# Index products of a sparse attention with full 128 by 128 stationaries

## The chip, the cores and the metric

The kernel runs on one core of a Trainium2 chip. The metric is device time in microseconds (us) of one execution of the whole program. A core has TensorE (PE, with PEld for its weight loads), VectorE (DVE), ScalarE (ACT), GpSimd (POOL) and SyncE (SP), which here issues the weight transfers. Each engine runs its own list of instructions in order, and they wait for each other by semaphores.

## What is computed

One layer of a streaming encoder for two request groups that share weights: a prompt of 256 tokens and a sample of 64 tokens with a past of 256. The layer has a combined input projection, three branches (an mLSTM memory, a sparse attention, a cross-attention into 256 memory tokens), a gated merge, an output projection and a convolutional feed-forward part. All inputs are fp32. The change touches the indexer of the sparse attention, which scores every key for every query with 8 index heads of 64 features and one shared index key:

```python
def dsa_block(q, qi, wi, qpos, k_all, v_all, ki_all, topk):
    ...
    logits = jnp.einsum('bqhd,bsd->bqhs', qi.astype(f32), ki_all.astype(f32)) * (I_DH ** -0.5)
    score = jnp.einsum('bqhs,bqh->bqs', jax.nn.relu(logits), wi.astype(f32)) * (I_HEADS ** -0.5)
    score = jnp.where(admissible[None], score, NEG)
    _, idx = lax.top_k(score, topk)
    ...
```

For the prompt the keys are its own 256 tokens; for the sample they are the 256 of the cache and the 64 new ones.

## The kernel before, and what sets the order of work

Features lie on partitions and tokens run along the free dimension (T = 320: 256 prompt tokens, then 64 sample tokens). The weights stream in units of 128x1024 through a ring of four slots: SP loads `w_raw`, ACT rounds it to `w_hi` (L945), DVE subtracts to get `w_lo` (L1349), and PE computes each output tile of 128 columns as three products per 128 rows of input (L554 to L556: hi by hi, hi by lo, lo by hi). ACT and DVE prepare a unit two units ahead (`LEAD`). `tile_x` is one such output tile: two units, 48 products. Small attention products of one phase are put between the tiles of a later one, written out by hand in each engine's own list.

The phase of the change is the loop over nine input tiles, `for t in range(9)`, once in each engine's list. Tile 0 holds gate rows and the index key, tiles 1 to 4 hold the index query with two heads each, tiles 5 and 6 the attention key, tiles 7 and 8 the value.

- The index key is copied twice from PSUM by DVE at t = 0 (L1570, L1571), to partitions 0 to 63 and 64 to 127 of `ki2`. The key is then rotated: DVE swaps partitions (L1560, `swap`), POOL multiplies and adds (L2012 to L2018, `rope`; semaphore `b_rp`).
- The index query `iqT[:, n, :]` holds head 2n on partitions 0 to 63 and head 2n + 1 on 64 to 127. It is copied by ACT (L1074), swapped by DVE and rotated by POOL.
- The cached index key `kic` is loaded twice by POOL (L1998), once for each half of the partitions.
- The index products stand behind tiles t = 5 to 8 on PE (L691 to L703, through the helper `mm`, so that all show as L593): for each head of the pair two prompt products (query of 128 tokens as the stationary, 128 and 256 keys moving), then for each head two sample products (query of 64 tokens, 256 cached and 64 new keys moving). The stationaries cover 64 partitions, half of the array's rows. ACT takes the relu of the logits (L1060, L1065), DVE adds them up with the index weights (`accs`).
- At t = 2 DVE swaps the second query pair and computes `m_rows` (L1498 to L1501); at t = 3 `b_rows`, the scans of L1508, and at t = 4 `a_rows`. PE transposes those rows behind tile 5 and the gate rows (`ifw`) behind tile 4 (`turn`, shown as L590).
- POOL, before its part in this phase, stores and loads for the memory attention; its load of the next head's cache waits for PE (`k_load`, L1948).

An fp32 product shows in the trace as two passes of PE, each with its own weight load.

Of the kernel before, what the change touches and what calls it, by code (L numbers as in the profile page):

```python
# [26 lines left out]
P = 128  # L27
D = 2048
TP, TS = 256, 64
T = TP + TS  # L30
PAST = 256
SS = PAST + TS
CH = 64
# [42 lines left out]
KEYS = P + TP  # L76
# [112 lines left out]
def layer(nc, a, o):  # L189

    with ExitStack() as ctx:
# [12 lines left out]
        def at(name, off, shape, dt=F32):  # L204
            size = int(np.prod(shape)) * 4
            assert off + size <= END, name
            return nc.alloc_sbuf_tensor_at(name, [P] + shape, dt, offset=BASE + off)
# [72 lines left out]
        msk = wb("mask_bias", [KEYS + SS])  # L280

        rb = Region(R_BB, R_K)
        iqT = rb("index_qT", [4, T])
        ki2 = rb("index_kT", [T])
        kic = rb("index_kT_cache", [PAST])
        c_p = at("c_probs", rb.off, [3, NMEM])
        rlp = rb("relu_prompt", [2, KEYS])
        c_pT = at("c_probsT", rb.off, [2, T])
# [1 line left out]
        xr = rb("gate_rows", [2, XW])  # L290
        ra = Region(R_BA, R_BB)
        vraw = ra("vT_raw", [2, T])
        ifw = ra("if_iw_raw", [T])
        fsh = ra("f_shifted", [T])
        rt = ra("rope_swapped", [2, T])
# [58 lines left out]
        G, M = psum[0:2], psum[2:8]  # L354
# [3 lines left out]
        def sem(name):  # L358
            return ctx.enter_context(nc.semaphore(name))


        tables_in, cache_in, gains_in, ident_in, rows_in = (sem(n) for n in ("tables_in", "cache_in", "gains_in", "identity_in",
                                                                             "rows_in"))
# [11 lines left out]
        sums, variances, roots = sem("sums"), sem("variances"), sem("roots")  # L375
        n_x, n_hi, n_lo = sem("norm_x"), sem("norm_hi"), sem("norm_lo")
        c_pad, a_pad = sem("c_q_padding"), sem("a_padding")
        hT_in, hT_rest = sem("hT_in"), sem("hT_rest")
        c_kf, c_ck, c_cv, c_mvn, c_ko, c_vo = (sem("c_" + n) for n in (
            "k_features", "cache_k", "cache_v", "v_tokens", "k_out", "v_out"))  # L380
# [2 lines left out]
        b_vx, b_gx, b_v, b_if, b_iw, b_sw, b_rp, b_kio, b_vo = (  # L383
            sem("b_" + n) for n in ("v_transposed", "gates_transposed", "v_tokens", "if_rows",
                                    "index_w", "swapped", "roped", "k_out", "v_out"))
        i_lg, i_relu, i_acc = (sem("i_" + n) for n in ("logits", "relu", "score"))
# [148 lines left out]
        def _(pe):  # L535
# [56 lines left out]
            def mm(out, lhsT, rhs, first=True, last=True):  # L592
                return pe.matmul(out, lhsT, rhs, start=first, stop=last)  # L593
# [78 lines left out]
            for t in range(9):  # L672
                tile_x(pl, t, 2 * t, c0=CH if 1 <= t < 5 else 0)
                for name, h in C_SLOTS.get(2 * CHD + t, ()):
                    stages[name](h)
                if t == 4:
                    pe.wait_ge(c_lo, 2 * CHD + 2)
                    pe.wait_ge(cache_in, 64)
                    pe.wait_ge(b_if, 1)
                    for u in range(3):  # L680
                        n = P if u < 2 else TS
                        last = turn(M[2][0:n, u * 32:u * 32 + 32], ifw[0:32, u * P:u * P + n])
                    last.then_inc(b_gx, 1)
                if t == 5:
                    pe.wait_ge(g_a, 1)
                    for u in range(3):
                        n = P if u < 2 else TS
                        turn(M[1][0:n, 32 + u * MH:32 + u * MH + MH], mrow[0:MH, u * P:u * P + n])
                        last = turn(M[1][0:n, u * MH:u * MH + MH], arow[0:MH, u * P:u * P + n])
                    last.then_inc(b_gx, 1)  # L690
                if t >= 5:  # L691
                    n = t - 5
                    pe.wait_ge(b_rp, n + 2)
                    if n:
                        pe.wait_ge(i_relu, 4 * n)
                    for e in range(2):
                        q = 64 * e
                        mm(M[3 + e][:, 0:P], iqT[q:q + 64, n, 0:P], ki2[q:q + 64, 0:P])
                        mm(M[3 + e][:, P:KEYS], iqT[q:q + 64, n, P:TP], ki2[q:q + 64, 0:TP]).then_inc(i_lg, 1)
                    for e in range(2):  # L700
                        q, b = 64 * e, M[(5, 0)[e]]
                        mm(b[0:TS, 0:PAST], iqT[q:q + 64, n, TP:T], kic[q:q + 64, :])
                        mm(b[0:TS, PAST:SS], iqT[q:q + 64, n, TP:T], ki2[q:q + 64, TP:T]).then_inc(i_lg, 1)  # L703


            def head(i, e):
# [168 lines left out]
            for g in range(GROUPS):  # L875
# [6 lines left out]
                for part in range(2):  # L882
                    for e in range(2):
                        b = pl.bank(e)
# [451 lines left out]
        def _(dve):  # L1336
# [158 lines left out]
            def m_rows():  # L1495
                dve.wait_ge(g_l, 1)
                dve.wait_ge(g_0, 1)
                own.did(dve.scalar_tensor_tensor(lf[0:MH, :], g_f[0:MH, :], 0.0, g_1[0:MH, :], ALU.min, ALU.subtract))  # L1498
                own.settle()
                own.did(dve.tensor_tensor_scan(mrow[0:MH, 0:TP], lf[0:MH, 0:TP], g_i[0:MH, 0:TP], 0.0, ALU.add, ALU.max))  # L1500
                own.did(dve.tensor_tensor_scan(mrow[0:MH, TP:T], lf[0:MH, TP:T], g_i[0:MH, TP:T], mcol[0:MH, 0:1],  # L1501
                                               ALU.add, ALU.max))
# [61 lines left out]
            for t in range(9):  # L1564
                split(pl, 2 * t, 2 * t + 1)
                b = pl.bank(t)
                if t == 0:
                    dve.wait_ge(w_used, pl.through(1))
                    own.did(dve.tensor_copy(ifw[0:32, :], G[b][0:32, 0:T]))
                    dve.tensor_copy(ki2[64:P, :], G[b][64:P, 0:T])  # L1570
                    own.did(dve.tensor_copy(ki2[0:64, :], G[b][64:P, 0:T]))  # L1571
                    own.settle()
                    dve.sem_inc(bank_read[b], 1)
                    dve.sem_inc(b_if, 1)
                    dve.stream_shuffle(fsh[0:32, :], ifw[0:32, :], SHIFT8).then_inc(g_f8, 1)
                    swap(0, [rt[:, 0, :]], [ki2[:, :]], SWAP64)
                for name, h in C_SLOTS.get(2 * CHD + t, ()):
                    stages[name](h)
                if 2 <= t < 6:
                    n = t - 2  # L1580
                    dve.wait_ge(bank_read[pl.bank(n + 1)], pl.bank_read(n + 1))
                    swap(n + 1, [rt[:, (n + 1) % 2, CH:T]], [iqT[:, n, CH:T]], SWAP64)
                if t == 2:
                    m_rows()
                if t == 3:
                    b_rows()
                if t == 4:
                    a_rows()
                if t == 5:
                    dve.wait_ge(b_gx, 1)  # L1590
                    dve.tensor_scalar(iw[:, 0:2, :], M[2][:, 0:64].rearrange("p (u c) -> p u c", u=2)[:, :, 16:24],
                                      IH ** -0.5, None, ALU.mult)
                    own.did(dve.tensor_scalar(iw[0:TS, 2, :], M[2][0:TS, 80:88], IH ** -0.5, None, ALU.mult))
                    own.settle()
                    dve.sem_inc(b_iw, 1)
                    x_rows()
                if t == 6:
                    dve.wait_ge(b_gx, 2)
                    dve.tensor_copy(acol[:, 0:2, :], M[1][:, 0:2 * MH].rearrange("p (u c) -> p u c", u=2))
                    dve.tensor_copy(acol[0:TS, 2, :], M[1][0:TS, 2 * MH:3 * MH]).then_inc(b_iw, 1)  # L1600
                if 6 <= t < 8:
                    j = t - 6
                    r = rt[0:32, (j + 5) % 2, :]
                    dve.wait_ge(bank_read[pl.bank(j + 5)], pl.bank_read(j + 5))
                    swap(j + 5, [r[:, 0:TP], r[:, TP:T]], [kTp[0:32, j, :], kTs[0:32, j, PAST:SS]], SWAP128)
                if t >= 7:
                    read_tile(pl, t, 2 * t + 1, vraw[:, t - 7, :])
                if t >= 5:
                    accs(t - 5)
# [133 lines left out]
            for t in range(AH):  # L1743
                i, e = t // 2, t % 2
# [183 lines left out]
            for n in range(1, len(Y_BATCHES), 2):  # L1928
                u, q = Y_BATCHES[n]
# [10 lines left out]
        def _(pool):  # L1940
# [53 lines left out]
            plc = place(U_C, T_C)  # L1994
            pool.wait_ge(c_mvn, CHD)
            pool.wait_ge(c_kf, CHD)
            for n in range(2):
                pool.dma_start(kic[64 * n:64 * n + 64, :], a["cache_dsa_kidxT"]).then_inc(cache_in, 16)  # L1998
            for h in range(1, CHD):
                k_load(h)  # L2000
                v_load(h)
# [64 lines left out]
            pool.wait_ge(b_rp, 7)  # L2066
            pool.dma_start(o["p_k"], kTp[:, :, :]).then_inc(b_kio, 16)
            pool.dma_start(o["s_k"], kTs[:, :, PAST:SS]).then_inc(b_kio, 16)
            pool.dma_start(o["kidx"], ki2[0:64, :]).then_inc(b_kio, 16)
            with pool.Fori(0, MH // 2 - 1) as i:  # L2070
                for e in range(2):
                    a_store(i * 2 + e)
# [2 lines left out]
            for t in range(AH):  # L2075
                i, e = t // 2, t % 2
# [92 lines left out]
```

## Time and profile before

| | |
|---|---|
| median of 3 runs | 2142.07 us (2141.74 to 2142.34) |
| profiled execution | 2141.76 us, of which the span of the trace is 2140.1 us |
| busy share of the span | PE 100%, PEld 99%, DVE 57%, ACT 42%, POOL 5% |
| mean granted clock of TensorE | 0.999 |
| chain that ended last | PE 99% |

The span is the time from the first to the last instruction. "Busy" is the share of it in which an engine runs something. Matmuls are pipelined, so PE's records overlap; the distance between their starts says what a pass costs, and not its recorded length. The chain is followed back from the last instruction, at each step to what released it. In a timeline, neighbouring instructions of one kind are merged into one row, with their start, the time from the first start to the last end, and their number (x8). "64*128" ahead of a shape is the stationary: rows by columns of the array. A shape behind it belongs to the first of the merged ones.

### The profile page before, as it was taken

To read this page: it belongs to the slowest core of one execution; us is meant where nothing else is said; L and a number is where in the kernel's file an instruction comes from. 1 tells how busy PE (TensorE), PEld (TensorE's weight loads), DVE (VectorE), ACT (ScalarE), POOL (GpSimd) and SP (SyncE) were. 2 spreads that over 40 slices of the span, in tenths; PEclk is the share of its full clock that TensorE was granted. 3 is DMA by queue.
4 is the path that set the end of the run, shared out by engine and by line. 5 is a ranking of instruction groups with operands and counts; after the bars stand their busy time and mean duration, and the time that the engine had idled before them with its cause. 6 is when DMAs were issued, how large, how long until landed. Compare 5 with 4: busy or idle time off the path is not lost.

```text
span 2140.1 us, 39914 instructions
## 1 busy us (share of the span) xinstructions
PE 2130.2 (100%) x14565; PEld 2114.1 (99%) x14565; DVE 1216.6 (57%) x1921; ACT 905.5 (42%) x1519; POOL 106.6 (5%) x158
## 2 busy tenths in 40 slices
PE   9999999999999999999999999999999999999998
PEld 8999999999999999999999999999999999999998
DVE  7746645445644444444445666656665666656675
ACT  6434433334433333333333544444444444444455
POOL 2202301002200000000000000000000000000000
PEclk9999999999999999999999999999999999999999
DMA  8654444444344444444454444454444444454443
GB/s 312 220 171 129 151 150 152 147 148 130 100 150 156 146 149 148 156 140 156 150 196 149 146 152 142 140 166 145 151 137 155 155 147 138 149 164 147 147 139 130
DMA packets 96752, 329.42 MB, mean 154 GB/s; under 512 B 11656, under 2 KB 19976, under 8 KB 96528
## 3 DMA queue, kind: packets, MB, share of 16 engines
q1 hardware_dynamic: 92768, 315.44, 45.2%
q0 software_dynamic: 3456, 9.49, 1.6%
q10 hardware_dynamic: 432, 3.15, 0.4%
q8 instruction: 68, 1.11, 0.2%
q14 instruction: 28, 0.23, 0.0%
HBM read 321.30 MB, written 6.73 MB: 153 GB/s over the span
## 4 chain that ended last, share of the span: by engine, by line
PE 99%; DMA 0%; DVE 0%; ACT 0%; SPq 0%; issue 0%; DVEq 0%; ACTq 0%
PE bank L554 30%; PE bank L556 30%; PE bank L555 30%; PE bank L593 3%; PE bank L590 1%; PE bank L584 1%; PE bank L585 1%; PE bank L573 1%; PE bank L586 1%; PE bank L575 1%; PE bank L574 1%; PE bank L896 1%; PE bank L894 1%; PE bank L895 1%; DMA w_raw<-in_w_mem 0%; DVE w_lo L1349 0%
## 5 line engine op out<-in xcount | busy, mean ns | idle before, releaser
L554 PE MATMUL bank<-xn_hi,w_hi 128*128 128x320 f32 (+1 forms) x3088 | 957.5, 310 | 0.0
L556 PE MATMUL bank<-xn_hi,w_lo 128*128 128x320 f32 (+1 forms) x3088 | 952.5, 308 | 0.0
L555 PE MATMUL bank<-xn_lo,w_hi 128*128 128x320 f32 (+1 forms) x3088 | 952.4, 308 | 0.0
L1349 DVE TENSOR_TENSOR w_lo<-w_raw,w_hi 128x1024 fp32r<-128x1024 f32 x625 | 745.6, 1229 | 335.2 <-ACT w_hi L945 333.2
L945 ACT CAST w_hi<-w_raw 128x1024 fp32r<-128x1024 f32 x625 | 631.6, 1047 | 185.8 <-PE bank L556 154.4
L554 PEld LDWEIGHTS bank<-xn_hi,w_hi 128*128 128x128 f32 x3088 | 580.1, 188 | 0.8
L555 PEld LDWEIGHTS bank<-xn_lo,w_hi 128*128 128x128 f32 x3088 | 580.1, 188 | 0.5
L556 PEld LDWEIGHTS bank<-xn_hi,w_lo 128*128 128x128 f32 x3088 | 579.9, 188 | 0.0
L556 PE MATMUL bank<-y_hi,w_lo 128*128 128x320 f32 x616 | 189.9, 308 | 0.0
L555 PE MATMUL bank<-y_lo,w_hi 128*128 128x320 f32 x616 | 189.9, 308 | 0.0
L554 PE MATMUL bank<-y_hi,w_hi 128*128 128x320 f32 x616 | 189.9, 308 | 0.0
L1265 ACT ACTIVATE conv<-u_ext,conv_cols 128x322 f32<-128x322 f32 x88 | 58.0, 659 | 249.5 <-DVE u_ext L1843 249.5
L554 PE MATMUL bank<-branch_hi,w_hi 128*128 128x320 f32 x384 | 118.9, 310 | 0.4 <-DVE branch_lo L1739 0.4
L555 PE MATMUL bank<-branch_lo,w_hi 128*128 128x320 f32 x384 | 118.7, 309 | 0.0
L556 PE MATMUL bank<-branch_hi,w_lo 128*128 128x320 f32 x384 | 118.7, 309 | 0.0
L556 PEld LDWEIGHTS bank<-y_hi,w_lo 128*128 128x128 f32 x616 | 115.6, 188 | 0.0
L554 PEld LDWEIGHTS bank<-y_hi,w_hi 128*128 128x128 f32 x616 | 115.6, 188 | 0.0
L555 PEld LDWEIGHTS bank<-y_lo,w_hi 128*128 128x128 f32 x616 | 115.6, 188 | 0.0
L1806 DVE TENSOR_TENSOR hT<-hT,bank 128x320 f32 (+1 forms) x80 | 39.0, 487 | 131.0 <-PE bank L556 131.0
L952 ACT ACTIVATE gate_tanh<-bank 128x320 f32<-128x320 f32 x48 | 21.0, 437 | 201.8 <-PE bank L556 201.8
L1847 DVE SCALAR_TENSOR_TENSOR conv<-u_ext,conv_cols,conv 128x322 f32<-128x322 f32 x88 | 48.8, 555 | 91.3 <-ACT conv L1265 91.3
L1842 DVE TENSOR_TENSOR u_ext<-bank,ffn_norm_var 128x256 f32<-128x256 f32 x88 | 37.4, 425 | 84.6 <-PE bank L556 83.1
(330 smaller groups left out, 2005.9 us busy)
## 6 DMA issues: line engine op xcount, KB each, us to landing
w_raw<-in_w_in SPq DMA_DIRECT2D x210, 512.0 KB, 3.8
w_raw<-in_w_up SPq DMA_DIRECT2D x176, 512.0 KB, 4.0
w_raw<-in_w_down SPq DMA_DIRECT2D x64, 512.0 KB, 3.6
w_raw<-in_w_branch SPq DMA_DIRECT2D x48, 512.0 KB, 3.4
w_raw<-in_w_out SPq DMA_DIRECT2D x32, 512.0 KB, 4.0
w_raw<-in_w_mem SPq DMA_DIRECT2D x31, 512.0 KB, 5.4
w_raw<-in_w_down SPq DMA_DIRECT2D x64, 192.0 KB, 3.2
xT<-in_xT SPq DMA_DIRECT2D x4, 640.0 KB, 9.2
```

The source lines that it names most:

```text
L554: pe.matmul(out, h, hi[:, k0 + k, c0:n], start=un == 0 and k == 0, stop=False)
L555: pe.matmul(out, h, lo[:, k0 + k, c0:n], start=False, stop=False)
L556: last = pe.matmul(out, l, hi[:, k0 + k, c0:n], start=False, stop=un == len(units) - 1 and k == nk - 1)
L573: pe.matmul(out, h[:, k, c], mhi[:, k_, :], start=k_ == 0 and e == 0, stop=False)
L574: pe.matmul(out, h[:, k, c], mlo[:, k_, :], start=False, stop=False)
L593: return pe.matmul(out, lhsT, rhs, start=first, stop=last)
L945: act.copy(whi[:, pl.slot(j), :, :], raw[:, pl.slot(j), :, :]).then_inc(w_hi, 1)
L1265: act.activation(cbuf[:, e, 0:T + 2], ext[:, e, 2:E2], ACT.Identity, scale=ccols[:, 2, ds(col, 1)], bias=ccols[:, 3, ds(col, 1)]).then_inc ...
L1349: dve.tensor_tensor(wlo[:, pl.slot(j), :, :], raw[:, pl.slot(j), :, :], f32(whi[:, pl.slot(j), :, :]), ALU.subtract).then_inc(w_lo, 1)
L1806: dve.tensor_tensor(hT[:, k, :], hT[:, k, :], G[b][:, 0:T], ALU.add).then_inc(bank_read[b], 1)
L1842: dve.tensor_tensor(ext[:, e, 2:2 + TP], G[b][:, 0:TP], fnv[:, 2, 0:TP], ALU.mult)
L1847: own.did(dve.scalar_tensor_tensor(c, ext[:, e, 1:T + 3], ccols[:, 1, ds(col, 1)], c, ALU.mult, ALU.add))
```

## The change

The key is kept twice in a tile `kz` of two halves: half 0 holds the key on partitions 0 to 63 and zeros on 64 to 127, half 1 the other way round. The same is done for the cached key in `kic`. The stationary is then the whole index query, both heads on 128 partitions, and the zeros of the moving operand take out the head that isn't wanted. For the sample the query is read 128 columns wide: 64 of the sample, and the 64 behind them, which are zeros (the first columns of the next pair, or a new padding behind the last). The unrotated key keeps its own tile `ki2`, now in another region; DVE copies it into the two halves of `kz` at t = 2, behind a wait for its rotation and for the zeros. POOL writes the zeros ahead of the loads of the cached key. PE waits for the copies. The number of index products and the moving columns stay as they are.

```diff
@@ -280,9 +280,10 @@
         rb = Region(R_BB, R_K)
-        iqT = rb("index_qT", [4, T])
-        ki2 = rb("index_kT", [T])
-        kic = rb("index_kT_cache", [PAST])
+        iq_all = rb("index_qT", [4 * T + CH])
+        iqT = iq_all[:, 0:4 * T].rearrange("p (n t) -> p n t", n=4)
+        kz = rb("index_kT_halves", [2, T])
+        kic = rb("index_kT_cache_halves", [2, PAST])
...
         vraw = ra("vT_raw", [2, T])
+        ki2 = ra("index_kT", [T])
...
@@ -691,16 +694,16 @@
                     pe.wait_ge(b_rp, n + 2)
+                    pe.wait_ge(i_kz, 1)
                     if n:
                         pe.wait_ge(i_relu, 4 * n)
                     for e in range(2):
-                        q = 64 * e
-                        mm(M[3 + e][:, 0:P], iqT[q:q + 64, n, 0:P], ki2[q:q + 64, 0:P])
-                        mm(M[3 + e][:, P:KEYS], iqT[q:q + 64, n, P:TP], ki2[q:q + 64, 0:TP]).then_inc(i_lg, 1)
+                        mm(M[3 + e][:, 0:P], iqT[:, n, 0:P], kz[:, e, 0:P])
+                        mm(M[3 + e][:, P:KEYS], iqT[:, n, P:TP], kz[:, e, 0:TP]).then_inc(i_lg, 1)
                     for e in range(2):
-                        q, b = 64 * e, M[(5, 0)[e]]
-                        mm(b[0:TS, 0:PAST], iqT[q:q + 64, n, TP:T], kic[q:q + 64, :])
-                        mm(b[0:TS, PAST:SS], iqT[q:q + 64, n, TP:T], ki2[q:q + 64, TP:T]).then_inc(i_lg, 1)
+                        b, q = M[(5, 0)[e]], iq_all[:, n * T + TP:n * T + TP + P]
+                        mm(b[:, 0:PAST], q, kic[:, e, :])
+                        mm(b[:, PAST:SS], q, kz[:, e, TP:T]).then_inc(i_lg, 1)
...
@@ -1581,6 +1584,10 @@
                 if t == 2:
+                    dve.wait_ge(b_rp, 1)
+                    dve.wait_ge(i_zero, 1)
+                    dve.tensor_copy(kz[0:64, 0, :], ki2[0:64, :])
+                    dve.tensor_copy(kz[64:P, 1, :], ki2[64:P, :]).then_inc(i_kz, 1)
                     m_rows()
@@ -1994,8 +2001,12 @@
             pool.wait_ge(c_mvn, CHD)
             pool.wait_ge(c_kf, CHD)
+            pool.memset(kz[:, :, :], 0.0)
+            pool.memset(iq_all[:, 4 * T:4 * T + CH], 0.0)
+            pool.memset(kic[:, :, :], 0.0).then_inc(i_zero, 1)
+            pool.wait_ge(i_zero, 1)
             for n in range(2):
-                pool.dma_start(kic[64 * n:64 * n + 64, :], a["cache_dsa_kidxT"]).then_inc(cache_in, 16)
+                pool.dma_start(kic[64 * n:64 * n + 64, n, :], a["cache_dsa_kidxT"]).then_inc(cache_in, 16)
...
-            pool.dma_start(o["kidx"], ki2[0:64, :]).then_inc(b_kio, 16)
+            pool.dma_start(o["kidx"], kz[0:64, 0, :]).then_inc(b_kio, 16)
```

## Rows read from the trace of the kernel before

**Rows 1.** The page: granted clock in 40 slices, chain that ended last.
```profile
PEclk9999999999999999999999999999999999999999
...
PE 99%; DMA 0%; DVE 0%; ACT 0%; SPq 0%; issue 0%; DVEq 0%; ACTq 0%
```

**Rows 2.** Waits of PE: us in total, times, longest us (the longest one).
```profile
PE bank L647 <- DVE zeros L1433: 2.1, 1, 2.1
```

**Rows 3.** Timeline of PE, index stage t = 6: start us, us, instruction.
```profile
227.02 0.31 PE L554 MATMUL bank<-xn_hi,w_hi 128*128 128x320 f32 x1
...
227.31 0.31 PE L556 MATMUL bank<-xn_hi,w_lo 128*128 128x320 f32 x1
227.55 0.93 PE L593 MATMUL bank<-index_kT,index_qT 64*128 64x128 f32 x8
228.41 0.66 PE L593 MATMUL bank<-index_kT_cache,index_qT 64*64 64x256 f32 x4
...
229.11 0.42 PE L554 MATMUL bank<-xn_hi,w_hi 128*128 128x320 f32 x1
229.37 0.31 PE L555 MATMUL bank<-xn_lo,w_hi 128*128 128x320 f32 x1
```

**Rows 4.** Timeline of PE's weight loads, the same stage.
```profile
228.41 0.20 PEld L593 LDWEIGHTS bank<-index_kT_cache,index_qT 64*64 64x64 f32 x4 [0.33 <-issue]
```

**Rows 5.** Timeline of PE, first attention score stage: prompt products, then the sample's.
```profile
522.94 1.48 PE L593 MATMUL bank<-kT_prompt,q_prompt 128*128 128x128 f32 x8
524.25 0.70 PE L593 MATMUL bank<-kT_sample,q_sample 128*128 128x320 f32 x2
```

**Rows 6.** Timeline of PE, value stage of the memory attention, second block.
```profile
140.61 1.08 PE L593 MATMUL bank<-c_probsT,mem_v_tokens 128*128 128x256 f32 x4
141.53 0.55 PE L593 MATMUL bank<-c_probsT,cache_mem_v_head 128*128 128x64 f32 x4
141.92 0.43 PE L593 MATMUL bank<-mem_k_features,c_q_features 128*128 128x256 f32 x1
```

**Rows 7.** Timeline of PE, first score stage of the memory attention.
```profile
121.89 0.31 PE L556 MATMUL bank<-xn_hi,w_lo 128*128 128x320 f32 x1
122.03 1.89 PE L593 MATMUL bank<-mem_k_features,c_q_features 128*128 128x256 f32 x8
123.76 1.03 PE L593 MATMUL bank<-cache_mem_kT,c_q_features 128*128 128x256 f32 x4
...
124.77 0.30 PE L555 MATMUL bank<-xn_lo,w_hi 128*128 128x320 f32 x1
```

**Rows 8.** Timeline of PE, index stage t = 5.
```profile
218.75 0.93 PE L593 MATMUL bank<-index_kT,index_qT 64*128 64x128 f32 x8
...
220.56 0.31 PE L555 MATMUL bank<-xn_lo,w_hi 128*128 128x320 f32 x1
```

**Rows 9.** Line L1710: durations ns min/median/max, first and last start us.
```profile
L1710 DVE COPY mask_bias<-mask_bias x1: 321/321/321, 497.1 to 497.1; 64x320 f32<-64x320 f32 x1
```

**Rows 10.** Timeline of DVE from t = 2 on.
```profile
200.60 0.46 DVE L1498 SCALAR_TENSOR_TENSOR log_f<-gate_f,gate_tmp 8x320 f32<-8x320 f32 x1
...
203.50 1.21 DVE L1349 TENSOR_TENSOR w_lo<-w_raw,w_hi 128x1024 fp32r<-128x1024 f32 x1
...
208.52 1.58 DVE L1349 TENSOR_TENSOR w_lo<-w_raw,w_hi 128x1024 fp32r<-128x1024 f32 x1
```

**Rows 11.** Timeline of PE, first pass of input tile 5.
```profile
211.11 0.41 PE L554 MATMUL bank<-xn_hi,w_hi 128*128 128x320 f32 x1
```

**Rows 12.** Timeline of POOL: a cache load, and rotations of the index query.
```profile
125.08 0.57 POOL L1948 DMA_DIRECT2D cache_mem_kT<-in_cache_mem_kT  x1 [20.81 <-PE bank L593]
...
200.79 0.88 POOL L2012 TENSOR_TENSOR rope_swapped<-rope_swapped,shape_consts 128x256 f32<-128x256 f32 x1 [13.84 <-DVE rope_swapped L1560]
201.63 3.67 POOL L2014 TENSOR_TENSOR index_qT<-index_qT,shape_consts 128x256 f32<-128x256 f32 x1
...
208.23 0.79 POOL L2018 TENSOR_TENSOR index_qT<-index_qT,rope_swapped 128x256 f32<-128x256 f32 x1
```

**Rows 13.** Timeline of POOL, a memset.
```profile
237.83 0.41 POOL L2059 MEMSET a_features<- 128x384 f32 x1
```

## What the change should do to the time

> **What bounds the kernel now.** I read the page first [rows 1]: TensorE (PE) is 99% of the chain that ended last, at nine tenths or more of the full clock (the 2.4 GHz level) in every slice. Then the waits of PE alone [rows 2]: there are three, the longest 2.1 us, before its first product; the other two are of 0.5 us or less, and none is near the index products. So the time is the sum of what PE issues. An edit counts by what it adds to PE's own sequence, or if it starves PE of weights (`w_lo` from VectorE, DVE) or of an operand. Work on DVE, ACT and GpSimd (POOL) counts at nothing while it stays ahead of PE. So the order is: the PE timeline of an index stage, PE timelines of full-array work with the same column counts, and last DVE and POOL where the two new copies go.
>
> **PE, the index stage as it is.** There are four such stages, after input tiles t = 5 to 8. Stage t = 6 [rows 3]: the tile's last pass starts at 227.31, the second pass of the next tile at 229.37 (I measure to the second, since the first is stretched). In plain running two passes take 0.29 (227.02 to 227.31). So the stage costs 229.37 - 227.31 - 0.29 = 1.77 us. An fp32 product shows as two passes, each with a weight load. The eight passes of the four prompt products (64 rows, 128 columns; moving 128 and 256) lie between 227.55 and 228.41: 0.86 us. Inside the 1.77 are three costs of changing array shape: the first index pass starts 0.24 after the last tile pass, where 0.15 is usual; weight loading stands for 0.33 us before the 64x64 loads [rows 4]; and the first pass behind the stage takes 0.26 to the next, 0.11 more than usual.
>
> **PE, the same columns on the full array.** The attention score stage [rows 5] has four fp32 128x128 products with exactly the prompt's column counts (128, 256, 128, 256): eight passes from 522.94 to 524.25, 1.31 us. Against 0.86 this says that the two heads' products now run side by side: head e = 0 sits on partitions 0 to 63, e = 1 on 64 to 127, and eight passes take two thirds of what they would one after another. Full stationaries occupy all rows, zeros included, and queue up. The Trainium skill, "TensorEngine Tiling (Array Packing)", section Key Properties, has both sides of this: different tiles can run weight loads and matmuls in parallel, and a change of tiling mode drains the engine. The first rule speaks against the change, the second for it; the rows weigh them at 1.31 against 0.86 for the prompt part.
>
> For the sample part there will be, for each head, a product of 256 and one of 64 moving columns, both with a 128x128 stationary. The memory attention's value stage has that mix twice per block [rows 6]: four passes of 256 and four of 64 columns from 140.61 to 141.92, 1.31 us, counting the later pass that the loads of the short ones hold back. In the changed kernel they alternate by head, but the counts are these: 1.31 us for both heads. Together 2.62 us.
>
> Does a full-array stage also pay for its way in and out? The memory scores [rows 7]: 124.77 - 121.89 - 0.29 = 2.59 us for twelve passes of 256 columns, of which eight took 1.73 (122.03 to 123.76), 0.216 each; twelve are 2.59. Nothing is left for the edges. So 2.62 stands against 1.77: **+0.85 us for each of t = 6, 7 and 8, 2.55 us**.
>
> Stage t = 5 differs [rows 8]: small turns (8 rows) run right before it, so the way in from a small shape stays, paid in front of the first full pass (0.11 as above), and only the way out goes. Before: first index pass 218.75, second pass of the next tile 220.56, 1.81 us. After: 0.11 + 2.62 + 0.15 = 2.88. **+1.07 us.** Sum on PE: **+3.6 us**.
>
> The new wait of PE on the key halves costs nothing if it is met: four waits stand at the head of the memory scores, which start 0.15 after the tile's last pass as usual [rows 7]. The copies it waits for run near 201, the first index stage at 218.75: 17 us of cover. Everything on PE is queued behind that wait, so if it came late, the end would move by the whole delay.
>
> **DVE: two waits and two copies at t = 2.** They stand between the second swap and the `m_rows` operations of 200.60 [rows 10]. Both waits are met: POOL had been idle for 13.84 us before 200.79 [rows 12], so the key's rotation was over by 187, and the zeros are written before any of the memory attention. Price of a copy: the trace has one SBUF-to-SBUF fp32 copy of the same 64x320, 0.32 us [rows 9]. I take 0.64 for both, as the nearest row; ends 0.3 (the second copy starting under the first) and 2.4 (rival 1). DVE has next to no idle time from there past 211, so the delay runs on to each `w_lo`. The one that matters is the first half of tile 5: `w_lo` from 208.52 for 1.58 us, ready at 210.10, and PE starts tile 5 at 211.11 [rows 10, 11]. Margin 1.0 us. 0.64 fits: price 0; without that cover it would be up to 0.64. The scans and `arow` rows move back too; PE turns them only after tile 5, at 218. Moved with them are the later swaps, and so POOL's rotations, the first of which is wanted at 218.75 and is over some 12 us before.
>
> **POOL.** Three memsets (640, 64 and 512 columns) and a wait on them go ahead of the two loads of the cached index key. By the row 128x384 in 0.41 [rows 13], about 1.1 ns a column, they take 1.3 us. Queued behind are those two loads, wanted only by 210, and a load that waits for PE until 125.08 with 20.8 us of idle POOL [rows 12]. Price 0, under that idle; without it, still only 1.3 us on a queue that PE doesn't wait for. The index key's store reads another tile of the same size: 0. ACT reads the same columns of the logits; its last relu of a stage moves back by about the 0.85 by which PE's next tile moves too: 0.
>
> **Sum.** 2141.76 (profiled execution; span 2140.1 and 1.7 around it) + 3.6 = 2145.4. The median of the runs shown is 0.31 above the profiled one: **2145.7 us**, +0.17%. A measurement of this kernel can tell about 0.2%, 4.3 us, from no change; so the forecast is no change that counts, just inside the line. The mechanism's own bounds: +3.0, if alternation hides 0.15 us of the short passes' loads a stage; +4.4, if 0.2 a stage for changes of shape stays at the edges.
>
> **Rivals.**
> 1. *PE stalls for tile 5 behind the delayed DVE* (slower by over 0.2%). The copies meet POOL's rotation of 200.79, and the two engines disturb each other [rows 10, 12]: POOL's next operation took 3.67 us against 0.88 and 0.79, and the `w_lo` of 208.52, which met POOL's add of 208.23 to 209.02, took 1.58 against 1.21 for the one of 203.50. If a copy has to wait out two POOL operations of 0.88, the delay is 0.64 + 1.76 = 2.4 us; past the margin of 1.0 PE stands for 1.4. It decides from a delay of 1.65 on (0.65 of stall takes 2145.7 over 2146.35): 2146.4 to 2147.1. Against it: at 201.63 it was POOL that slowed. Chance 0.15.
> 2. *The change of shape is the larger cost.* Were the prompt's 0.86 us no gain of running side by side, full stationaries would leave the passes as they are, and the edges would go: 0.09 + 0.11 at three stages, 0.11 at the fourth, 0.7 us, so 2141.4 from the median of 2142.1. The skill's rule on drains alone would give this. Against it: full passes of equal columns took 1.31. Chance 0.08.
> 3. *Full stationaries cost more than the like rows show*, by 0.3 us a stage, because the wait at its head delays the early weight loads: 2146.9. Against it: rows 7. Chance 0.03. *Faster by over 0.2%*: nothing offers 4.3 us, as the four stages hold only 7.1. Chance 0.02.
>
> **How the numbers follow.** The forecast has 0.72, and 0.05 of that lies over the line of +4.3 us. Slower by over 0.2%: 0.05 + 0.15 + 0.03 = 0.23. Within 0.2%: 0.67 + 0.08 = 0.75. Faster: 0.02. The range goes from 2143.2, halfway between the lower bound (2145.1) and rival 2, to 2147.8, rival 1's 2147.1 with the 0.7 by which the upper bound lies over the forecast. It leaves out rival 2, the faster case and a few hundredths of the rest.
>
> **What would show it.** In the changed kernel's PE timeline an index stage should cost about 2.6 us, its eight prompt passes about 1.31, weight loading should not stand inside it, and the next tile's first pass should take 0.15, not 0.26. DVE should show two copies of some 0.3 us near 200.6, the `w_lo` for tile 5 about 0.6 later, and PE no new wait. The prediction is wrong if index passes still start in pairs, if a copy takes several times 0.3, or if PE waits for `w_lo` at 211.

## The result, and the profile after

The changed kernel took 2146.44 us (median of 14 runs, 2145.75 to 2147.13) against 2142.07 (14 runs, 2141.20 to 2142.89): +4.37 us, ratio 1.002 with a 95% interval of 1.0013 to 1.0027. So it is slower, and by about the 0.2% that counts as the line; that line lies inside the interval, so slower by more than 0.2% is not shown. The profiled execution took 2146.98 us with a span of 2144.9, at a mean granted clock of 0.999 as before.

The page of the changed kernel: the chain that ended last is PE's for 99%, as in [rows 1], and the clock row is the same.

```profile
PEclk9999999999999999999999999999999999999999
```

The PE timeline of the index stage t = 6, the counterpart of [rows 3]:

```profile
229.57 0.31 PE L559 MATMUL bank<-xn_hi,w_lo 128*128 128x320 f32 x1
229.72 1.47 PE L596 MATMUL bank<-index_kT_halves,index_qT 128*128 128x128 f32 x8
231.03 0.59 PE L596 MATMUL bank<-index_kT_cache_halves,index_qT 128*128 128x256 f32 x2
231.46 0.33 PE L596 MATMUL bank<-index_kT_halves,index_qT 128*128 128x64 f32 x2
231.63 0.65 PE L596 MATMUL bank<-index_kT_cache_halves,index_qT 128*128 128x256 f32 x2
232.12 0.33 PE L596 MATMUL bank<-index_kT_halves,index_qT 128*128 128x64 f32 x2
232.25 0.39 PE L557 MATMUL bank<-xn_hi,w_hi 128*128 128x320 f32 x1
232.49 0.30 PE L558 MATMUL bank<-xn_lo,w_hi 128*128 128x320 f32 x1
```

By the measure of the prediction the stage costs 232.49 - 229.57 - 0.29 = 2.63 us, against 1.77 before. The eight prompt passes take 231.03 - 229.72 = 1.31. The way in takes 0.15, as between two passes of the tile. On the way out the next tile's first pass still takes 232.49 - 232.25 = 0.24 to the next, where 0.15 is usual. The array is 128*128 on both sides there, so it isn't a change of shape; that the weight loads of the short passes hold it back, as in [rows 6], was not tested.

The waits of PE (us in total, times, longest), where [rows 2] showed the longest of three:

```profile
PE bank L650 <- DVE zeros L1436: 2.1, 1, 2.1
PE bank L576 <- DVE w_lo L1444: 1.8, 2, 1.3
...
PE bank L587 <- DVE w_lo L1352: 0.2, 1, 0.2
PE bank L557 <- DVE w_lo L1352: 0.2, 1, 0.2
```

The rows of L576 and L587 belong to the first 15 us of the program (the kernel before has one wait of 0.5 there). The last row is new: PE waits for the weights of an input tile. It isn't tile 5, as the first rival of the prediction had it, but tile 4. PE's timeline there, then DVE's from the second swap on (the counterpart of [rows 10]) and POOL's (of [rows 12]):

```profile
205.69 0.28 PE L559 MATMUL bank<-xn_hi,w_lo 128*128 128x256 f32 x1
206.13 0.35 PE L557 MATMUL bank<-xn_hi,w_hi 128*128 128x256 f32 x1 [0.15 <-DVE w_lo L1352]
206.32 0.28 PE L558 MATMUL bank<-xn_lo,w_hi 128*128 128x256 f32 x1
```

```profile
201.42 0.30 DVE L1589 COPY index_kT_halves<-index_kT 64x320 f32<-64x320 f32 x1
201.74 0.80 DVE L1590 COPY index_kT_halves<-index_kT 64x320 f32<-64x320 f32 x1
202.57 0.91 DVE L1501 SCALAR_TENSOR_TENSOR log_f<-gate_f,gate_tmp 8x320 f32<-8x320 f32 x1
203.51 1.11 DVE L1503 TENSOR_TENSOR_SCAN m_rows<-log_f,gate_i 8x256 f32<-8x256 f32 x1
...
204.79 1.19 DVE L1352 TENSOR_TENSOR w_lo<-w_raw,w_hi 128x1024 fp32r<-128x1024 f32 x1
...
210.72 2.36 DVE L1352 TENSOR_TENSOR w_lo<-w_raw,w_hi 128x1024 fp32r<-128x1024 f32 x2
```

```profile
201.61 0.74 POOL L2023 TENSOR_TENSOR rope_swapped<-rope_swapped,shape_consts 128x256 f32<-128x256 f32 x1 [13.84 <-DVE rope_swapped L1563]
202.32 0.82 POOL L2025 TENSOR_TENSOR index_qT<-index_qT,shape_consts 128x256 f32<-128x256 f32 x1
203.21 0.86 POOL L2029 TENSOR_TENSOR index_qT<-index_qT,rope_swapped 128x256 f32<-128x256 f32 x1
...
209.62 0.74 POOL L2029 TENSOR_TENSOR index_qT<-index_qT,rope_swapped 128x256 f32<-128x256 f32 x1
```

PE's first pass of tile 4 starts 0.44 after the tile before, where 0.12 is usual, and takes 0.19 to the next, where 0.12 is usual: 0.32 and 0.07 more, which is the 0.37 found below to 0.02.

On DVE the first copy takes 0.30 us. The second starts while POOL runs and takes 0.80, to 202.54, 0.2 past the end of POOL's first operation. The next operation takes 0.91 where it took 0.46 in [rows 10]. So POOL's operations took 0.74 to 0.86 and DVE paid: the reverse of [rows 12], where POOL took 3.67 us for one of them.

**Where the time went.** I lined up the last pass of each tile in the two traces and noted by how much the changed kernel was late. It was 0.83 us late after 15 us, 0.37 more from tile 4 on, 1.06 more after index stage t = 5, and 0.86 more after each of t = 6, 7 and 8, then constant to the end: 0.83 + 0.37 + 3.64 = 4.84, the difference of the spans. The first part arises where PE waits for the very first weights (the rows of L576 and L587 above); no edit is near it, and it is a matter of experiment 8. One more part lies outside the span: the runs of the changed kernel spend 2.05 us (2.00 to 2.08) there, those of the kernel before 1.78 (1.65 to 1.92, the 33 runs beside experiments 1 to 4).

### The profile page after: what moved, and what is told of

The parts are those of the page before. It is cut to its first block, busy times and chain, and to the rows that moved or that the text cites. A ratio compares the mean times of both kernels' runs of the same rounds, so it can differ in the third digit from the quotient of the medians.

```text
span 2144.9 us, 39921 instructions
## 1 busy us (share of the span) xinstructions
PE 2133.5 (99%) x14565; PEld 2118.7 (99%) x14565; DVE 1218.0 (57%) x1923; ACT 906.5 (42%) x1519; POOL 105.0 (5%) x161
## 3 DMA queue, kind: packets, MB, share of 16 engines
q8 instruction: 68, 1.11, 0.2%
## 4 chain that ended last, share of the span: by engine, by line
PE 99%; DVE 0%; DMA 0%; ACT 0%; issue 0%; SPq 0%; DVEq 0%; ACTq 0%
PE bank L557 30%; PE bank L558 29%; PE bank L559 29%; PE bank L596 3%; PE bank L593 1%; PE bank L587 1%; PE bank L588 1%; PE bank L576 1%; PE bank L589 1%; PE bank L578 1%; PE bank L577 1%; PE bank L897 1%; PE bank L899 1%; PE bank L898 1%; DMA w_raw<-in_w_mem 0%; DVE w_lo L1352 0%
```

## Experiments

All are compared with the kernel before on the same chip, by the runs' medians. The table gives for each the difference of the medians, then three parts: the index stages and the late start of tile 4, read from lining up the traces as above, and the time outside the span, the median over all runs of time minus span, against the kernel before beside it.

| | median - before | stages | tile 4 | outside the span | sum of parts |
|---|---|---|---|---|---|
| changed kernel, first result | +4.37 | 3.64 | 0.37 | 0.27 | 4.28 |
| 1 both heads on the same rows | +4.79 | 4.73 | 0 | 0.01 | 4.74 |
| 2 products on half the rows | +0.68 | 0 | 0.37 | 0.27 | 0.64 |
| 3 copies one tile earlier | +3.77 | 3.64 | 0 | 0.25 | 3.89 |
| 4 sample query padded, half rows | -0.12 | 0 | 0 | 0 | 0 |
| 5 copies done twice | +5.32 | 3.64 | 1.11 | 0.63 | 5.38 |
| 6 only the prompt's full | +2.53 | 1.98 | 0.37 | 0.26 | 2.61 |
| 7 only the sample's full | +2.94 | 2.45 | 0.38 | 0.26 | 3.09 |
| 8 changed kernel again | +4.26 | 3.64 | 0.37 | 0.24 | 4.25 |
| 9 two semaphores more | -0.19 | 0 | 0 | 0 | 0 |
| 10 two DVE copies more | -0.19 | 0 | 0 | 0 | 0 |
| 11 three memsets more | +0.17 | 0 | 0 | 0.28 | 0.28 |
| 12 one memset more | 0.00 | 0 | 0 | 0 | 0 |

The medians of one kernel scatter by some 0.2 us from set to set, and the sums of the parts agree with them within that. The intervals of the ratios are about 0.09% (1.9 us) to either side, so for the small differences the traces and the spans carry the argument, not the medians.

### 1. Is it the neighbour on the other rows?

In the kernel before, for both heads:

```diff
-                        q = 64 * e
+                        q = 0
...
-                        q, b = 64 * e, M[(5, 0)[e]]
+                        q, b = 0, M[(5, 0)[e]]
```

> The kernel before, with both heads' index products read from partitions 0 to 63 (the second head's scores are computed from the first head's query, so the output of the sparse attention differs). Stationaries, moving columns, passes and changes of array shape stay; only the partner on the other half of the rows is gone. Theory 'side by side': eight prompt passes take about 1.31 us instead of 0.86, the stage about 2.6 to 2.8 instead of 1.77, the whole +3.5 to +4.5 us against the kernel before, as the changed kernel. Rival 'a pass of 64 rows is cheaper by itself': the stage stays at 1.77 and the time at that of before.

Timeline of PE, stage t = 6:

```profile
228.80 0.31 PE L556 MATMUL bank<-xn_hi,w_lo 128*128 128x320 f32 x1
229.03 1.57 PE L593 MATMUL bank<-index_kT,index_qT 64*128 64x128 f32 x8
230.54 0.64 PE L593 MATMUL bank<-index_kT_cache,index_qT 64*64 64x256 f32 x2
231.02 0.27 PE L593 MATMUL bank<-index_kT,index_qT 64*64 64x64 f32 x2
231.14 0.59 PE L593 MATMUL bank<-index_kT_cache,index_qT 64*64 64x256 f32 x2
231.57 0.27 PE L593 MATMUL bank<-index_kT,index_qT 64*64 64x64 f32 x2
231.77 0.41 PE L554 MATMUL bank<-xn_hi,w_hi 128*128 128x320 f32 x1
232.03 0.31 PE L555 MATMUL bank<-xn_lo,w_hi 128*128 128x320 f32 x1
```

The stage costs 2.94 us: 1.17 more than the 1.77 of [rows 3], with the same number, shape and size of products. A pass on 64 rows isn't cheaper by itself; it is the partner on the other rows that makes the stage short. All three figures came out over what was expected: 1.51 us for the eight passes and not 1.31, a stage of 2.94 and not 2.6 to 2.8, +4.79 and not 3.5 to 4.5. The 1.31 was that of full passes; here a change of shape stands ahead of the eight and another behind. The sample rows show it too: four merged passes of 64x256 in [rows 3], since both heads' ran together, and here two and two. The kernel is even slower than the changed one, since it has lost the overlap and still changes shape: 2.94 - 2.63 = 0.3 us per stage. That is a net figure: the changes of shape cost this much more than the shorter weight loads of the 64-column stationaries save (experiment 4 has 0.1 for those loads with the heads side by side). The prediction quotes two rules from the Trainium skill, "TensorEngine Tiling (Array Packing)", section Key Properties, and the traces agree with both, with prices: 1.17 us a stage for running side by side, 0.3 net for the changes of mode. That a drain of the engine is what a change costs, no trace shows by itself.

### 2. What is left without the full stationaries

```diff
-                        mm(M[3 + e][:, 0:P], iqT[:, n, 0:P], kz[:, e, 0:P])
+                        q = slice(64 * e, 64 * e + 64)
+                        mm(M[3 + e][:, 0:P], iqT[q, n, 0:P], kz[q, e, 0:P])
...
-                        mm(b[:, 0:PAST], q, kic[:, e, :])
+                        mm(b[0:TS, 0:PAST], iqT[q, n, TP:T], kic[q, e, :])
```

> The changed kernel with its index products taken from 64-row slices of the same tiles, as before the change; zeros, copies and waits on VectorE and GpSimd stay. Theory: the 3.64 us of the four stages go, what is left against the kernel before is the stall in front of input tile 4, 0.3 to 0.4 us, PE's start of tile 4 about 0.31 late. Rival 'the rest of the measured +4.4 also comes from the copies and zeros' (0.8 us more at the program's start in the profile): +0.8 to +1.2 us against before.

+0.68 us, between the 0.3 to 0.4 of the theory and the 0.8 to 1.2 of the rival: both missed. The stages are those of the kernel before, tile 4 starts 0.37 us late, and 2.05 us lie outside the span. There was more than the theory has, but not where the rival looked for it: not at the start of the program, where PE is 0.23 late and not 0.8, but outside the span, which neither had thought of. So the full stationaries themselves are worth the 3.64 of the four stages and nothing else.

### 3. Copies where DVE is idle

```diff
-                if t == 2:
+                if t == 1:
                     dve.wait_ge(b_rp, 1)
                     dve.wait_ge(i_zero, 1)
                     dve.tensor_copy(kz[0:64, 0, :], ki2[0:64, :])
                     dve.tensor_copy(kz[64:P, 1, :], ki2[64:P, :]).then_inc(i_kz, 1)
+                if t == 2:
                     m_rows()
```

> The changed kernel with the two copies of the key, and the waits ahead of them, one tile earlier on VectorE (t = 1 instead of 2), where it has 3 us of idle time before the weights of the next tile. Theory: no copy runs beside a GpSimd rotation, both take 0.3 us, PE doesn't wait in front of tile 4, and the kernel is 0.4 us faster than the changed one (+3.6 to +4.0 against before). Rival: PE's wait in front of tile 4 is not from these copies, and stays at 0.3 us.

Timeline of DVE at t = 1:

```profile
192.13 0.31 DVE L1589 COPY index_kT_halves<-index_kT 64x320 f32<-64x320 f32 x1
192.46 0.32 DVE L1590 COPY index_kT_halves<-index_kT 64x320 f32<-64x320 f32 x1
195.18 2.36 DVE L1352 TENSOR_TENSOR w_lo<-w_raw,w_hi 128x1024 fp32r<-128x1024 f32 x2 [2.40 <-ACT w_hi L948]
```

Both copies take 0.3 us, the price of [rows 9], and DVE still idles 2.4 us behind them. PE doesn't wait before tile 4. The median is 3.77 over the kernel before, as expected. So the 0.37 came from where the copies stood. This is the best form of the change that was tried, and it still loses by what the stages cost.

### 4. One shape for the whole stage, on half the rows

In the kernel before:

```diff
-                        mm(b[0:TS, 0:PAST], iqT[q:q + 64, n, TP:T], kic[q:q + 64, :])
-                        mm(b[0:TS, PAST:SS], iqT[q:q + 64, n, TP:T], ki2[q:q + 64, TP:T]).then_inc(i_lg, 1)
+                        qs_ = iq_all[q:q + 64, n * T + TP:n * T + TP + P]
+                        mm(b[:, 0:PAST], qs_, kic[q:q + 64, :])
+                        mm(b[:, PAST:SS], qs_, ki2[q:q + 64, TP:T]).then_inc(i_lg, 1)
```

> The kernel before, with only the sample query padded to 128 columns, in 64-row stationaries, so the whole stage keeps one array shape (64 rows by 128 columns). Theory: the 0.33 us of standing weight loads inside the stage goes, while 64-column passes get longer loads; side by side the sample part takes 0.65 to 0.7 us from its first pass, the stage 1.55 to 1.75 us against 1.77, the whole -0.9 to 0 us. Rival 'a wider stationary costs its longer load in each pass': stage 1.9 us or more, +0.5 us.

```profile
227.11 0.31 PE L557 MATMUL bank<-xn_hi,w_lo 128*128 128x320 f32 x1
227.35 0.93 PE L594 MATMUL bank<-index_kT,index_qT 64*128 64x128 f32 x8
228.11 0.70 PE L594 MATMUL bank<-index_kT_cache,index_qT 64*128 64x256 f32 x4
228.54 0.44 PE L594 MATMUL bank<-index_kT,index_qT 64*128 64x64 f32 x4
228.91 0.41 PE L555 MATMUL bank<-xn_hi,w_hi 128*128 128x320 f32 x1
229.16 0.30 PE L556 MATMUL bank<-xn_lo,w_hi 128*128 128x320 f32 x1
```

The stage costs 229.16 - 227.11 - 0.29 = 1.76 us, the 1.77 of before and just over the 1.55 to 1.75 expected. The sample part begins 0.76 after the prompt's and not 0.86, so 0.1 is saved at the change of shape, though weight loading stood for 0.33 us there in [rows 4]: most of those 0.33 cost PE nothing. It then takes 0.80 and not 0.70, since the longer loads come with every short pass. A draw.

### 5. Twice the copies

```diff
+                    dve.tensor_copy(kd[0:64, 0, :], ki2[0:64, :])
+                    dve.tensor_copy(kd[64:P, 1, :], ki2[64:P, :])
                     dve.tensor_copy(kz[0:64, 0, :], ki2[0:64, :])
```

> The changed kernel with the two key copies on VectorE done twice, the first pair into a spare tile. Theory (the copies at t = 2 leave PE waiting for the weights of input tile 4, 0.37 us past a margin of 1.4): two more copies of 0.3 us, and up to 1 us more if each meets GpSimd, put PE's start of tile 4 0.6 to 1.7 us later still, and the kernel 0.6 to 1.7 us over the changed one. Rival (the late start of tile 4 comes from something else): as the changed kernel.

The four copies on DVE, two of POOL's three operations, and PE's start of tile 4:

```profile
200.48 0.30 DVE L1590 COPY index_kT_spare<-index_kT 64x320 f32<-64x320 f32 x1
200.80 0.80 DVE L1591 COPY index_kT_spare<-index_kT 64x320 f32<-64x320 f32 x1
201.62 0.76 DVE L1592 COPY index_kT_halves<-index_kT 64x320 f32<-64x320 f32 x1
202.39 0.81 DVE L1593 COPY index_kT_halves<-index_kT 64x320 f32<-64x320 f32 x1
```

```profile
200.67 0.74 POOL L2026 TENSOR_TENSOR rope_swapped<-rope_swapped,shape_consts 128x256 f32<-128x256 f32 x1 [13.84 <-DVE rope_swapped L1564]
...
202.28 0.74 POOL L2032 TENSOR_TENSOR index_qT<-index_qT,rope_swapped 128x256 f32<-128x256 f32 x1
```

```profile
205.92 0.36 PE L558 MATMUL bank<-xn_hi,w_hi 128*128 128x256 f32 x1 [0.89 <-DVE w_lo L1353]
```

Tile 4 is now 1.11 us late instead of 0.37, as the theory of the stall wants: 0.74 more, at the low end of what was expected. The three copies that meet POOL's three operations take 0.76 to 0.81 each, about the length of one POOL operation; the one that starts before POOL does takes 0.30.

### 6 and 7. One part of the stage at a time

The changed kernel with the sample's products (6) or the prompt's products (7) taken back to 64 rows, by the lines of experiment 2.

> The changed kernel with the sample's products back in 64-row, 64-column stationaries and only the prompt's full. From the rows: prompt part 1.31 us without a way in from another shape, sample part as before with a change of shape on both sides. Stage 2.0 to 2.2 us against 1.77 before and 2.62 after; over four stages +0.9 to +1.8 us, with the stall before tile 4 +1.3 to +2.2 against the kernel before.

> The changed kernel with the prompt's products back in 64-row stationaries and only the sample's full. Prompt part 0.86 us with its way in, sample part 1.31 with the way back to the full array in front: stage 2.3 to 2.4 us against 1.77; over four stages +2.1 to +2.6 us, with the stall +2.5 to +3.0 against the kernel before.

Stage t = 6 of 6, then of 7:

```profile
228.54 0.31 PE L559 MATMUL bank<-xn_hi,w_lo 128*128 128x320 f32 x1
...
230.09 0.66 PE L596 MATMUL bank<-index_kT_cache_halves,index_qT 64*64 64x256 f32 x4
...
231.04 0.31 PE L558 MATMUL bank<-xn_lo,w_hi 128*128 128x320 f32 x1
```

```profile
228.42 0.31 PE L559 MATMUL bank<-xn_hi,w_lo 128*128 128x320 f32 x1
...
229.52 0.70 PE L596 MATMUL bank<-index_kT_cache_halves,index_qT 128*128 128x256 f32 x2
...
231.08 0.31 PE L558 MATMUL bank<-xn_lo,w_hi 128*128 128x320 f32 x1
```

2.21 us and 2.37 us against 1.77: +0.44 and +0.60. Together 1.04, more than the 0.86 of both at once, since each half-way form has a change of shape in the middle that the changed kernel hasn't. In 6 the prompt part takes 230.09 - 228.54 = 1.55 from the tile's last pass, against 231.03 - 229.57 = 1.46 in the changed kernel; in 7 the sample part takes 231.08 - 229.52 = 1.56, against 232.49 - 231.03 = 1.46. The medians, +2.53 and +2.94, were over the expected range (up to 2.2) for 6 and inside for 7. For 6 that is the stage t = 6 at the upper end of its range, t = 5's 0.64, and the 0.26 outside the span, which I hadn't counted.

### 8. The changed kernel again

No edit.

> The changed kernel as it is, profiled and timed again. In the first profile PE was 0.83 us late after its first 15 us, which no edit explains. Theory: that offset differs from execution to execution (0 to 1 us), while the stages (3.64) and the start of tile 4 (0.37) come out the same to 0.05; the median is again 4.0 to 4.5 over the kernel before. Rival: the offset belongs to this kernel and is 0.8 again.

The offset after 15 us is 0.07 here, against 0.83. In all profiles together it runs from -0.32 (experiment 9, the kernel before with two unused semaphores) to 0.83. So it differs from execution to execution. The stages (1.06, 0.86, 0.86, 0.86) and tile 4 (0.37) came out the same. The median is +4.26.

### 9 to 12. What lies outside the span

In the kernel before: two unused semaphores (9); two copies into a spare tile on DVE at t = 1 (10); memsets of a spare tile on POOL, where the change has its own (11), and one of the same 640 columns (12).

```diff
+            pool.memset(zsp[:, 0:320], 0.0)
+            pool.memset(zsp[:, 320:384], 0.0)
+            pool.memset(zsp[:, 384:640], 0.0)
             for n in range(2):
                 pool.dma_start(kic[64 * n:64 * n + 64, :], a["cache_dsa_kidxT"]).then_inc(cache_in, 16)
```

> The kernel before with two more semaphores that nothing uses. The runs so far leave 1.78 us of the device time outside the span for the kernel before, and 2.03 to 2.05 for all kernels with the change's zeros, copies and two semaphores (2.42 with the copies doubled). Theory 'the semaphores': 2.05 outside the span here, the time 0.25 over before. Rival 'more instructions': 1.78, and the time of before.

> The kernel before with two more copies of the key on VectorE at t = 1, into a spare tile, where VectorE is idle. Theory 'VectorE's instructions' (doubling the copies added 0.37 us outside the span): span as before, 2.0 to 2.15 us outside it, the time 0.25 to 0.4 over before. Rival 'the semaphores' or 'GpSimd's memsets': 1.78 outside.

> The kernel before with three more memsets on GpSimd (320, 64 and 256 columns of a spare tile) ahead of the loads of the cached index key. Theory 'GpSimd's instructions': 2.05 us outside the span against 1.78. Rival: 1.78. In both the span is that of before, 2140.2, since GpSimd idles 20 us behind them.

> The kernel before with one memset of 640 columns on GpSimd in place of the three (320, 64, 256) that added 0.28 us outside the span. Theory 'each further GpSimd instruction costs': 1.75 + 0.09 = 1.84 us outside the span. Rival 'a step, once GpSimd's list has grown past some size': 1.75 or 2.03. Rival 'the zeroed bytes': 2.03. The span stays at 2140.2 in all.

Time outside the span, median (lowest to highest): 1.74 us (1.63 to 1.84) with the semaphores, 1.75 (1.65 to 1.86) with the copies, 2.03 (2.00 to 2.09) with three memsets, against 1.75 (1.64 to 1.91) for the kernel before beside them; 1.78 (1.77 to 1.84) with one memset against 1.81. The spans were 2140.1 to 2140.2 in all four. So the three memsets alone bring the change's 0.27, although they run 20 us ahead of anything that waits. It isn't the bytes, which are the same in 12, and it doesn't grow evenly with the number, or one would have shown 0.09. Experiment 4, which has one more memset on POOL too (64 columns), also spent 1.77 there against 1.78. That fits a step somewhere between one and three more instructions on POOL. What the step is wasn't tried. Nor is it known why the two further copies on DVE in experiment 5 add 0.37 to the changed kernel's time outside the span, when two copies added to the kernel before add nothing.

## Why the prediction was right, and where not

**The stages, +3.6 us: right, 3.64 measured.** The prompt part was taken from the attention scores, 1.31, and measured 1.31; the stage at 2.62 measured 2.63; t = 5 at 2.88 measured 2.87, from the rows below. The edges cost nothing on the way in. On the way out they did: the next tile's first pass takes 0.24, where the prediction wanted 0.15 as its sign. The sample part took 232.25 - 231.03 = 1.22 up to that pass, and was put at 1.31. The two slips, 0.09 each, cancel, so the stage came out right to 0.01 with its last part split wrongly, and this closeness is in part luck. That the heads ran side by side was an inference from two durations; experiment 1 showed it. The second rival, in which the changes of shape decide, falls with it: their saving is real, but 0.3 us net a stage against 1.17.

The changed kernel's PE timeline at t = 5, the counterpart of [rows 8]:

```profile
219.96 1.58 PE L596 MATMUL bank<-index_kT_halves,index_qT 128*128 128x128 f32 x8
...
222.83 0.31 PE L558 MATMUL bank<-xn_lo,w_hi 128*128 128x320 f32 x1
```

**PE's new wait, 0: right.** The first index pass starts 0.15 after the tile's last (229.57 to 229.72).

**DVE's copies, 0: wrong, 0.37 us.** The step that failed is the size of the delay. It was put at 0.64, and measured (204.79 - 202.38) less the 0.82 by which everything was late there, 1.59: the second copy and the operation behind it took 0.80 and 0.91 beside POOL's operations, and not 0.32 and 0.46. By the prediction's own signs, a copy of several times 0.3 or a wait of PE for `w_lo` meant that it was wrong. The first rival had this mechanism and this size (up to 2.4), with a chance of 0.15. Forecast and rival both measured the margin at tile 5 only, because its weights came latest by the record. The weights of tile 4 came 1.42 us ahead of PE and get the whole delay first: 0.64 would have fitted there too, 1.59 is over by 0.17. The rest of the 0.37 is PE's restart: it starts 0.15 after `w_lo` is ready (204.79 + 1.19 to 206.13), and its first pass is stretched by 0.07, which accounts for it to 0.02. At tile 5 nothing was lost: its `w_lo` no longer met POOL's add (over at 210.36, before 210.72) and took its usual 1.2. So the rival was right in kind and wrong in place.

**POOL's memsets, 0: wrong, 0.27 us,** and of a kind that I had not looked for, since the trace ends with the span. I carried the 1.7 us around the span over unchanged. Three memsets cost 0.28 there, one cost nothing (experiments 11 and 12); why stays open.

**The sum.** 3.64 + 0.37 + 0.27 = 4.28 against +4.37 and +4.26 measured; forecast +3.6. (By the prediction's own figures its upper bound lies 4.4 - 3.6 = 0.8 over the forecast and not 0.7; nothing hangs on it.) The median of 2146.44 lies in the range (2143.2 to 2147.8). The +0.17% of the forecast became +0.20%, on the line between no change and slower, so the 0.75 given to no change was too sure: both missed terms added to the same side, and 0.65 us was all that it took.

## What to carry to other kernels

Where two products of 64 rows lie on opposite halves of the partitions, look at how close their passes start before padding them to the full array: if they run side by side, padding with zeros gives that up, and saves only the changes of shape. When work is put on an engine without idle time, follow the delay to every later user, the first one too, and where it meets GpSimd, allow for the length of the operation that the other engine is running: VectorE paid here, GpSimd in the kernel before. Compare time minus span as well as span.

## What the runs showed of the hardware

- PE started the products out of program order. The program has both products of head 0 ahead of those of head 1, but in [rows 3] all four passes over the cached keys start before the four over the new keys; with both heads on the same rows they come two and two, in program order (experiment 1). The eight prompt passes of [rows 3] take 0.86 us up to the sample's first pass, where the same on one half of the rows took 1.51 (229.03 to 230.54), the change of shape behind them included in both.
- An fp32 copy of 64x320 on VectorE took 0.30 to 0.32 us alone or when it started first, and 0.76 to 0.81 when a GpSimd operation was already running (experiments 3 and 5).
- Three small memsets on GpSimd, hidden under 20 us of idle time, made the program's time outside the span 0.28 us longer; one memset of as many columns did not (experiments 11 and 12).
